# Unread products in the routing, experts' units loaded in order of use, and three shorter ways in the norms and the second block

### What does this kernel compute?

```python
# first block, twice
x = x + 0.5 * swiglu(rmsnorm(x, ffn1_norm[l]), ffn1_w_gate[l], ffn1_w_up[l], ffn1_w_down[l])
...   # mixer: window attention, linear recurrence, memory attention, merged by gates
x = x + merged @ w_out[l]
x = x + 0.5 * swiglu(rmsnorm(x, ffn2_norm[l]), ffn2_w_gate[l], ffn2_w_up[l], ffn2_w_down[l])
# second block
h = rms_norm(x, norm1_gain); p = h @ w_in            # queries, keys, values, rwkv inputs, gates
q = rms_norm(heads(q), q_norm_gain); k = rms_norm(heads(k), k_norm_gain)
# rwkv7_time_mix
o = wkv7_scan(r, decay, k, v, kk, a)
o = ((o - mu) * lax.rsqrt(var + GN_EPS)) * ln_w + ln_b
o = (o + bonus) * g                                   # then @ w_rwkv_out
x = x + mixed @ w_out
x = x + hierarchical_moe(rms_norm(x, norm2_gain), ...)
# hierarchical_moe: a softmax router picks 1 of 4 groups and 2 of 8 experts in it for each token;
# 32 experts, each silu(x @ w_gate) * (x @ w_up) @ w_down with hidden width 512
```

### What does the change do?

Five parts:

1. TensorE's sums for a norm take the added squares and the fourth quarter separately (four products for each half of the tokens instead of two), and GpSimd's third addition is gone. The memory's norm (n = 1) is as before.
2. VectorE takes the six queries at step 7, ahead of its low part of unit 9, instead of at step 8.
3. The affine part of the output norm, the bonus and the gate are joined: `(o*w + b + bonus)*g` becomes `o*(w*g) + (bonus + b)*g`. The two factors are made while VectorE waits for the variance, and the product and the sum follow the norm at step 24.
4. The loads of experts' units from the seventh on are issued pair by pair, gate and up before down, in order of use.
5. Eleven products of the identity with 512 columns of x, which nothing reads, stand in TensorE's program in the routing: 3 behind the router, 5 behind the copied rows, 1 ahead of the first gather and 2 behind it.

```diff
+def sum_parts(t, both):
+    return [t.sums[:, 0:SEQ], t.sums[:, SEQ:2 * SEQ]] + ([t.gs[:, 0, :], t.gs[:, 1, :]] if both else [])
...
     def norm_sums(n):
         pe.wait_ge(m["squares_in"], n + 1)
...
+        if n != 1:
+            pe.wait_ge(m["squared"], squared_before(n - (n > 1)) + 4)
+        parts = sum_parts(t, n != 1)
         for h in range(TT):
-            for half in range(2):
-                at = half * SEQ + h * P
-                last = nc.tensor.matmul(ps[:, 3, 2 * h:2 * h + 2], t.sums[:, at:at + P], t.ones[:, 0:2], start=(half == 0), stop=(half == 1))
+            for i, x in enumerate(parts):
+                last = nc.tensor.matmul(ps[:, 3, 2 * h:2 * h + 2], x[:, h * P:(h + 1) * P], t.ones[:, 0:2], start=(i == 0), stop=(i == len(parts) - 1))
...   # the same for the norm ahead of the second block
         if s == 7:
             qk_norms()
+        if s == 7:
+            for i in range(6):
+                dve.wait_ge(m["qk_turned"], i // 2 + 1)
+                V.tensor_scalar(t.qT2[:, i, :], ps[:, 3 + i // 2, i % 2 * SEQ:(i % 2 + 1) * SEQ], c.par2[:, PAR2["qgain"]][:, i:i + 1], HEAD ** -0.5,
+                                ALU.mult, ALU.mult).then_inc(m["q_taken"], 1)
         if s not in (HELD - 2, HELD - 1):
             low(q + 2)
...
-        if s == 8:
-            for i in range(6):
-                dve.wait_ge(m["qk_turned"], i // 2 + 1)
...
         if s == HELD:
+            dve.wait_ge(m["gates_copied"], 1)
+            for i in range(RT):
+                last = V.scalar_tensor_tensor(t.bonus[:, i, :], t.bonus[:, i, :], c.par2[:, PAR2["ln_b"]][:, i:i + 1], t.gate2[:, i, :], ALU.add, ALU.mult)
+            do(last)
+            for i in range(RT):
+                last = V.tensor_scalar(t.gate2[:, i, :], t.gate2[:, i, :], c.par2[:, PAR2["ln_w"]][:, i:i + 1], None, ALU.mult)
+            do(last)
             dve.wait_ge(m["out_var"], 1)
...
             do(tt(flat(t.out2[:]), psf[:, 3072:4096], flat(t.out2[:]), ALU.mult))
-            for i in range(RT):
-                lw, lb = (c.par2[:, PAR2[x]][:, i:i + 1] for x in ("ln_w", "ln_b"))
-                last = V.tensor_scalar(t.out2[:, i, :], t.out2[:, i, :], lw, lb, ALU.mult, ALU.add)
-            do(last)
+            do(tt(t.out2[:], t.out2[:], t.gate2[:], ALU.mult))
+            do(tt(t.out2[:], t.out2[:], t.bonus[:], ALU.add), m["read_out"])
         if s == ATT_OUT2:
-            do(tt(t.out2[:], t.out2[:], t.bonus[:], ALU.add))
-            do(tt(t.out2[:], t.out2[:], t.gate2[:], ALU.mult), m["read_out"])
             dve.wait_ge(m["rwkv_high"], 1)
...
-    for p in range(PAIRS - 3):
-        for g in range(4 * p + GU_UNITS, 4 * p + GU_UNITS + 4):
+    for g in range(GU_UNITS, GU_UNITS + 4):
+        gate_up(g)
+    for g in range(DOWN_UNITS, DOWN_UNITS + 4):
+        down(g)
+    gate_up(11)
+    down(10)
+    down(11)
+    for p in range(3, PAIRS - 1):
+        for g in range(4 * p, 4 * p + 4):
             gate_up(g)
-        for g in range(4 * p + DOWN_UNITS, 4 * p + DOWN_UNITS + 4):
+        for g in range(4 * p, 4 * p + 4):
             down(g)
-    for load, g in ((gate_up, 59), (down, 58), (down, 59), (gate_up, 60), ...
+    for load, g in ((gate_up, 60), (gate_up, 61), (down, 60), ...
...
+    def keep_warm(n, bank):
+        for _ in range(n):
+            mm(ps[:, bank, :], c.ident[:], c.xT[:, 0:2, :].rearrange("p k s -> p (k s)"), start=True, stop=True)
...
     last.then_inc(m["router_done"], 1)
+    keep_warm(3, 3)
     pe.wait_ge(m["rows_copied"], 4)
...
+    keep_warm(5, 3)
     pe.wait_ge(m["assigned_ready"], 1)
...
+    keep_warm(1, 0)
     gather(0)
+    keep_warm(2, 0)
     turn_gathered(0)
...
     def x_squares(no):
-        for b, part in enumerate((t.squares[:], t.squares_more[:], t.gs[:].rearrange("p f q -> p (f q)")), 1):
+        for b, part in enumerate((t.squares[:], t.squares_more[:]), 1):
             pool.wait_ge(m["squared"], squared_before(no) + b + 1)
-            do(G.tensor_tensor(t.sums[:], t.sums[:], part, ALU.add), m["squares_in"] if b == 3 else None)
+            do(G.tensor_tensor(t.sums[:], t.sums[:], part, ALU.add), m["squares_in"] if b == 2 else None)
...
         x_squares(3 * l + 1)
+        pool.wait_ge(m["x_ready"], 4 * 3 * l + 4)
```

More of the change, by code:

```diff
@@ L1244, in second_tensor @@
             pe.wait_ge(m["squares_in"], 8)
+            pe.wait_ge(m["squared"], squared_before(6) + 4)
             for h in range(TT):
-                for half in range(2):
-                    at = half * SEQ + h * P
-                    mm(ps[:, 3, 2 * h:2 * h + 2], t.sums[:, at:at + P], t.ones[:, 0:2], start=(half == 0), stop=(half == 1))
+                for i, x in enumerate(sum_parts(t, True)):
+                    mm(ps[:, 3, 2 * h:2 * h + 2], x[:, h * P:(h + 1) * P], t.ones[:, 0:2], start=(i == 0), stop=(i == 3))
             pe.wait_ge(m["squares_done"], KT)
@@ L1631, in second_vector @@
                             t.sq_chunk[:, n % 2].rearrange("p t (h e) -> p t h e", e=HEAD), AX.X, ALU.add).then_inc(m["chunk_squared"], 1)
-        if s == 8:
-            for i in range(6):
-                dve.wait_ge(m["qk_turned"], i // 2 + 1)
-                V.tensor_scalar(t.qT2[:, i, :], ps[:, 3 + i // 2, i % 2 * SEQ:(i % 2 + 1) * SEQ], c.par2[:, PAR2["qgain"]][:, i:i + 1], HEAD ** -0.5,
-                                ALU.mult, ALU.mult).then_inc(m["q_taken"], 1)
         for u in range(6):
@@ L1816, in third_sync @@
     down(5)
-    for p in range(PAIRS - 3):
-        for g in range(4 * p + GU_UNITS, 4 * p + GU_UNITS + 4):
+    for g in range(GU_UNITS, GU_UNITS + 4):
[7 more added lines that the diff above has]
+        for g in range(4 * p, 4 * p + 4):
             gate_up(g)
-        for g in range(4 * p + DOWN_UNITS, 4 * p + DOWN_UNITS + 4):
+        for g in range(4 * p, 4 * p + 4):
             down(g)
-    for load, g in ((gate_up, 59), (down, 58), (down, 59), (gate_up, 60), (gate_up, 61), (down, 60), (down, 61), (gate_up, 62), (gate_up, 63), (down, 62), (down, 63)):
+    for load, g in ((gate_up, 60), (gate_up, 61), (down, 60), (down, 61), (gate_up, 62), (gate_up, 63), (down, 62), (down, 63)):
         load(g)
```

### What did one profiled run look like?

One profiled execution on the slowest core, in us unless ns is written; L12 is line 12 of the kernel. 1 busy time (PEld: TensorE's weight loads), 2 busy tenths in 40 slices (PEclk: granted clock), 3 DMA queues, 4 the chain that ended last, 5 costly groups with the idle time before them and its releaser, 6 DMA issues.

```text
span 2144.7 us, 36893 instructions
## 1 busy us (share of the span) xinstructions
PE 2057.8 (96%) x16420; PEld 1777.9 (83%) x16420; DVE 1122.7 (52%) x1274; ACT 836.1 (39%) x1008; POOL 219.5 (10%) x91
## 2 busy tenths in 40 slices
PE   7999999999999999999999999999988899999997
PEld 7999999999999999999999999998877344444433
DVE  6565666865555565666676555667666211111111
ACT  5444456543334443446645435547033111111111
POOL 4212000011112211200002111020000000000000
PEclk9999999999999999999999999999989899999999
DMA  6554533444454454533454544622039699999994
GB/s 250 184 195 163 191 136 140 179 161 184 184 178 178 183 198 177 180 136 146 168 190 171 190 177 165 234 108 99 3 108 379 275 426 426 424 426 424 426 426 188
DMA packets 61697, 470.65 MB, mean 219 GB/s; under 512 B 11233, under 2 KB 12385, under 8 KB 13281
## 3 DMA queue, kind: packets, MB, share of 16 engines
q1 hardware_dynamic: 61536, 468.27, 56.4%
HBM read 467.20 MB, written 1.05 MB: 218 GB/s over the span
## 4 chain that ended last, share of the span: by engine, by line
PE 84%; DMA 6%; DVE 5%; ACT 3%; issue 1%; POOL 1%; SPq 0%; ACTq 0%; DVEq 0%; POOLq 0%
PE psum L337 43%; PE psum L349 13%; PE psum L1887 8%; DMA down<-in_experts_dram 6%; PE psum L1926 4%; PE psum L1043 3%; PE psum L1144 2%; PE psum L1196 2%; DVE weights_low L706 1%; PE psum L1868 1%; PE psum L1907 1%; ACT weights_high L549 1%; PE psum L450 1%; POOL square_sums L2309 1%; PE psum L1875 1%
## 5 line engine op out<-in xcount | busy, mean ns | idle before, releaser
L549 ACT ACTIVATE weights_high<-weights_raw 128x2048 fp32r<-128x2048 f32 x246 | 470.4, 1914 | 706.3 <-PE psum L337 463.2
L706 DVE TENSOR_TENSOR weights_low<-weights_raw,weights_high 128x2048 fp32r<-128x2048 f32 x246 | 574.4, 2337 | 326.6 <-ACT weights_high L549 325.7
L337 PE MATMUL psum<-inputs_a_high,weights_high 128*128 128x256 f32 x1744 | 503.1, 288 | 10.9 <-DVE inputs_a_low L710 10.4
L337 PE MATMUL psum<-inputs_a_low,weights_high 128*128 128x256 f32 x1744 | 496.2, 285 | 0.0
L337 PE MATMUL psum<-inputs_a_high,weights_low 128*128 128x256 f32 x1744 | 496.1, 284 | 0.0
L337 PEld LDWEIGHTS psum<-inputs_a_high,weights_high 128*128 128x128 f32 x1744 | 337.5, 194 | 16.5 <-DVE weights_low L706 10.4
L337 PEld LDWEIGHTS psum<-inputs_a_low,weights_high 128*128 128x128 f32 x1744 | 337.6, 194 | 0.5
L337 PEld LDWEIGHTS psum<-inputs_a_high,weights_low 128*128 128x128 f32 x1744 | 337.3, 193 | 0.0
L337 PE MATMUL psum<-inputs_b_high,weights_high 128*128 128x256 f32 x896 | 255.1, 285 | 0.6 <-DVE weights_low L706 0.6
L337 PE MATMUL psum<-inputs_b_low,weights_high 128*128 128x256 f32 x896 | 254.2, 284 | 0.0
L337 PE MATMUL psum<-inputs_b_high,weights_low 128*128 128x256 f32 x896 | 254.2, 284 | 0.0
(11 more groups left out here) (498 smaller groups left out, 2799.2 us busy)
## 6 DMA issues: line engine op xcount, KB each, us to landing
weights_raw<-in_stream_dram SPq DMA_DIRECT2D x245, 1024.0 KB, 4.8
gate_up<-in_experts_dram SPq DMA_DIRECT2D x64, 2048.0 KB, 26.7
down<-in_experts_dram SPq DMA_DIRECT2D x64, 1024.0 KB, 24.8
rel_bias<-in_bias_dram SPq DMA_DIRECT2D x1, 2304.0 KB, 8.0
memory_turned<-in_memT_dram SPq DMA_DIRECT2D x2, 1024.0 KB, 8.3
residual_turned<-in_xT_dram SPq DMA_DIRECT2D x1, 1024.0 KB, 6.9
out_dram<-output_rows SPq DMA_DIRECT2D x4, 256.0 KB, 2.0
gate_a_blocks<-in_wa_dram SPq DMA_DIRECT2D x4, 128.0 KB, 5.1
```

The source lines that it names most:

```text
L337: last = nc.tensor.matmul(ps[:, bank, f * SEQ:(f + 1) * SEQ], x, y, start=(k == 0 and n == 0 and f == 0), stop=(k == kt - 1 and n == 2), s ...
L549: nc.scalar.activation(t.high[:, q % NBUF, :], t.raw[:, q % NBUF, :], ACT.Copy).then_inc(m["high_done"], 1)
L706: V.tensor_tensor(t.low[:, q % NBUF, :], t.raw[:, q % NBUF, :], t.high[:, q % NBUF, :].bitcast(F32), ALU.subtract).then_inc(m["split_done" ...
```

### What were the times without the change?

| | us |
|---|---|
| median of 3 runs (lowest to highest) | 2150.73 (2147.24 to 2152.64) |
| the profiled execution: time, span | 2146.62, 2144.7 |
| TensorE busy | 2057.8 (96%) |
| VectorE busy | 1122.7 (52%) |
| ScalarE busy | 836.1 (39%) |
| GpSimd busy | 219.5 (10%) |
| TensorE waited for GpSimd's square sums (all, longest) | 8.9, 3.6 |
| TensorE waited for down weights (all, times) | 13.7, 7 |
| mean granted TensorE clock | 0.979 of full speed |

### What was expected?

Up to the experts, what TensorE waits for sets the end; through most of the experts, the transfers do. Norms -9, queries -4.5, output norm -3.4, routing -5 and order -2 sum to about -24: 2128 us, likely 2119 to 2139.

### Faster or slower?

| | before | after |
|---|---|---|
| median of 3 runs, us | 2150.73 (2147.24 to 2152.64) | 2126.18 (2123.04 to 2129.03) |
| the profiled execution: time, span, us | 2146.62, 2144.7 | 2129.03, 2127.0 |
| TensorE waited for GpSimd's square sums, us | 8.9 | under 1 |
| TensorE waited for expert weights, us (times) | 13.7 (7, down) | 18.5 (14, gate and up) |
| mean granted TensorE clock, of full speed | 0.979 | 0.990 |

The account below looks back on a forecast made before the run.

Parts of the forecast that it names:

- the norms: Two norms: without GpSimd's last addition, about 6 us less each; longer sums cost 0.8 us in five other places: net -9.
- the order of loads: Experts' loads: an idle of 7 us near 1720 us absorbed by TensorE's lag, fewer waits for down units: -2 us.
- the queries: Recurrence's turning: TensorE no longer stands still through a conversion and two queries, nor runs its next unit cold: -4.5 us.
- the output norm: Bonus and gate steps leave the way from the last conversion to the branch's products; attention's products cover the rest: -3.4 us.
- the unread products: Routing: eleven products hold the clock, shortening the first experts' unit, the gather, its turning and the places: -5 us.
- The price: Routing: about 0.7 us comes back as unread products that run past their wait.

Follow-up runs that it names:

- the three other variants: The changed kernel with old sums (2126.54 us), with the old order of loads (2123.43 us), or with gate and up units 12 to 14 before down 10 and 11 (2125.55 us).
- the gap filled: The changed kernel with gate and up units 12 to 14 loaded ahead of down units 10 and 11: 2125.55 us, ratio 0.9924 to the kernel before.

### Why the time was right and two steps of the sum were not

**The forecast.** It named 2128 us from a sum of savings of 24 us, and the change ran at 2126.18 and, in a later timing, at 2127.97 us. Against the first three runs of the kernel before that is 24.5 us. Against 23 later runs of the kernel before, on one chip with the change, it is 10.9 us, a ratio of 0.9945 (0.9924 to 0.9966). That the sum met the first number is luck: it counted about 13 us too much (9 for the norms, some 4 for the order of loads, whose sign it had wrong), and the first three runs of the kernel before lay about 12 us above its later ones.

**The main cause.** What the change gives in the median is some 10 us, and it comes from the parts other than the norms: with the norms' part alone (no third addition, longer sums) the kernel took 2138.11 us, as the kernel before did (2138.88), and with all five parts 2127.97. By the traces these 10 are about 4 us for the queries, 3 for the output norm and 4 to 5 for the unread products, less 1 to 3 us for the order of loads. Only the last two were also taken out in a run of their own; the queries and the output norm rest on traces. The other 14 us of the first timing are differences between timings: 12 of them of the kernel before, which took 2147 to 2153 us in its first three runs and 2131 to 2153 in 44 later ones, and 2 of the changed kernel.

**The norms (forecast: 9 us less).** GpSimd adds up squares for each norm; the change drops its third addition, and TensorE sums one more part instead. This step failed. The forecast took the addition to last 5.95 us in two norms and to be worth 6 us in each. In fact there are four norms in which the addition and two conversions of VectorE (the low parts of weights) begin within 0.35 us of each other, and which goes first changes from one execution to another. In the first two the addition lost, as the forecast had read. In the other two of the same trace it won, and the conversion paid (start, length, engine, line, operation):

```profile
1138.92 1.57 POOL L2309 TENSOR_TENSOR square_sums<-square_sums,gate_scaled 128x512 f32<-128x512 f32 x1 [1.05 <-ACT gate_scaled L560]
...
1139.26 5.58 DVE L706 TENSOR_TENSOR weights_low<-weights_raw,weights_high 128x2048 fp32r<-128x2048 f32 x2
...
1330.69 1.57 POOL L2309 TENSOR_TENSOR square_sums<-square_sums,gate_scaled 128x512 f32<-128x512 f32 x1 [1.05 <-ACT gate_scaled L560]
...
1331.03 3.38 DVE L706 TENSOR_TENSOR weights_low<-weights_raw,weights_high 128x2048 fp32r<-128x2048 f32 x1
```

Where the addition loses, it takes 5.94 us. From the last addition to x to the spread of the norm, a lost norm takes 17.7 us (475.65 to 493.34 us in the kernel before) and a won one 12.0 (473.93 to 485.93 in the changed kernel with the old sums put back): 5.7 us each. By an estimate from these, all four lost cost 23 us; the 44 runs of the kernel before spread over 21.7. Not all scatter is of this kind: one of twelve runs without the third addition took 2146.05 us, where the others took at most 2141.03. The rows for this were in the trace before the forecast: the same line had additions of 1.57 and of 5.94 us, and the forecast counted the long ones without asking why their neighbours were short.

Two runs show what it is worth. With four waits of VectorE that let the addition go first, and nothing else changed, the kernel before fell by 4.7 us to 2134.19 and its spread from 14 us to 4. With the addition taken away and the longer sums put in, it took 2138.11 us, a ratio of 0.9999 (0.9985 to 1.0014) to the kernel before. This part removes the chance and pays it back: the sums take 1.68 us instead of 0.79 in each of six norms, 5.3 us in all, against about 0.6 us saved in the first norm. So in the median this step was worth nothing, where the forecast had 9 us. Against an execution that lost two norms it is worth what the forecast said: the norm ahead of the second block came 10.0 us earlier in the first trace after.

The Trainium skill, "SBUF — State Buffer", section "Who interferes with whom", says that a VectorE instruction with two SBUF inputs contends with a GpSimd instruction that reads SBUF, and that the one issued second is fully blocked by the other. The times agree with the waiting, but the addition stands behind two VectorE instructions and not one (5.94 us is 0.33, two conversions of 4.48 in all, and 1.13 more). The order does not show in the records: GpSimd's begins 0.33 us earlier whether it wins or loses.

Why the first three runs of the kernel before were so slow stays open. Its profiled execution there fits the account: 2146.62 us less two lost norms is 2135.2, and with the additions put first the profiled execution took 2134.69. But only 3 of the 44 later runs lie above the fastest of those three, so with the chances of the later runs three such in a row would be rare; whether the chances were others there, or something else was slower, no run shows.

**The queries (forecast: 4.5).** VectorE now takes the six queries ahead of a conversion and not behind it, so that TensorE does not stand still in the turning. Right in size. From the start of the turning to the next unit the kernel took 6.35 us (1381.7 to 1388.05) and now 3.1 (1374.3 to 1377.44), and that unit 5.74 instead of 6.96 us: 4.5 us. That unit in the kernel before:

```profile
1388.05 6.96 PE psum L1043 x48
```

In the first trace after, 2.6 us were lost ahead of the turning, where ScalarE waited 7.4 instead of 5.6 us for weights to arrive. From the turning to the sums of the recurrence's output, six traces with the new place of the queries took 189.6 to 191.3 us, and three with the old one 192.4 to 196.2.

**The output norm (forecast: 3.4).** The bonus and the gate are joined to the norm's affine part, which takes steps out of the way to the output products. The stretch from the sums of the recurrence's output to the last four units went from 47.9 to 44.7 us, 3.2 less; to the router's products it took 66.3 to 69.0 us in six traces with the new steps and 70.1 to 71.3 in three with the old. Not quite by the way forecast: the product and the sum, 1.24 us each, now hold up VectorE's `branch_gates` (L1614), so that TensorE waits 1.4 us for the gates, where it had waited 1.1 us for them and then 2.4 us for the recurrence's output. TensorE's waits, before and after (total us, times, longest):

```profile
PE psum L1196 <- DVE rwkv_out_low L1696: 2.4, 1, 2.4
...
PE psum L1202 <- DVE branch_gates L1614: 1.4, 1, 1.4
```

**The unread products (forecast: 5).** Eleven products that nothing reads were to hold the clock at its upper level through the routing. 5.2 us between the first two traces: from the products that give each token its place among its expert's rows (the places) to the first experts' unit 8.3 us instead of 11.5, and 7.1 us for that unit's first 32 records instead of 9.1. Without the eleven products the granted clock fell to 0.52 from the places to the gather, the gather took 3.79 us instead of 2.04 and the unit 8.78, and the median was 2129.74 us against 2123.4 to 2126.5 for the three other variants on that chip. But the products do not hold the clock in every execution: in the second trace of the changed kernel it stood at a mean of 0.73 from the places to the turning of the gathered rows, the gather took 3.34 us, and the saving was 3.8 us instead of 5.2 (9.7 us instead of 11.5, and the unit at 7.1). The price was also as forecast: the turning of the gathered rows begins 1.7 us behind the gather's end instead of 1.2.

**The order of loads (forecast: 2 less).** The change gives the one queue the experts' weights in order of use. This step failed in its sign. The idle stretch of 7 us was forecast and came (a DMA share of 0.32 between 1700 and 1710 us). What failed was that the 8 us by which TensorE lags the transfers at the end would absorb it and fewer waits would remain. Counted from the start of the first experts' unit, the last load landed 443 us later in both traces of the change and 436 with the old order put back, 7 us apart; the stretch behind it was 25.0 and 22.9 us against 28.7, so that it gave back 4 to 6 of the 7. Nor did waits become fewer: TensorE waited 18.5 us in 14 waits for gate and up units, where it had waited 13.7 in 7 for down units, and 16.1 in 8 with the old order put back in the changed kernel. The experts took 468.2 and 466.1 us in the two traces of the change, 464.8 with the old order and 464.6 with the gap filled. The cost is 1 to 3 us by the traces; the timed medians do not separate it.

### What carries over to other kernels?

When one line of the trace has one form and durations of 1.6 and 5.9 us, find out what the long ones overlap before you price it: a coin that each execution tosses gives a mean and a spread, and what its removal brings is measured against many runs, never against one profile. Compare the remedy with the smallest one that fixes the order (four waits brought 4.7 us here; taking the work off the engine brought none, as TensorE paid for it in every norm). Before loads are put in order of use, work out for each when its buffer comes free: here one load that waited for its buffer left the queue idle for 7 us.

### What was not expected of the hardware?

An addition of GpSimd (128x512, two inputs in SBUF) that began 0.33 us ahead of a VectorE subtraction of 128x2048 took 1.57 us or 5.94 us, and the subtraction then 3.38 us or an ordinary 2.28. Both came at different places of one execution, and at the same place in two executions of the same instructions. At the first three of the four places the records of VectorE, ScalarE and GpSimd in the 3 us ahead of the pair begin at the same distances, within some 10 to 20 ns, in both outcomes; they do not tell them apart.

The eleven unread products kept the granted clock at 1.00 through the routing in two traces of five. In the other three it fell to its lower level for 3.4 us about the gather, once in the very kernel that had held it before.
